# Feed-forward gate and up projections by one level of Strassen's algorithm, in a two-layer hybrid decoder step

## What was changed

Gate and up projections are no longer made tile by tile but in steps. A step makes 256 output features (two tiles) of gate or of up for all 520 positions, with all 1024 input features. The product of the weights A (transposed: 256 outputs x 1024 inputs) and the input B (1024 x 520) is cut in 2 x 2 blocks: A11 ... A22 of 128 outputs x 512 inputs, B11 ... B22 of 512 inputs x 260 positions. Instead of eight block products there are seven, each of 4 calls of the same shape as before, in the order P1, P2, P5, P6, P3, P7, P4:

- weight sums, 128 x (4 x 128): S1 = A21 + A22, S3 = A11 - A21, S2 = S1 - A11, S4 = A12 - S2
- input sums, 128 x (4 x 260), once per layer: T1 = B12 - B11, T3 = B22 - B12, T2 = B22 - T1, T4 = T2 - B21
- products: P1 = A11 B11, P2 = A12 B21, P3 = S4 B22, P4 = A22 T4, P5 = S1 T1, P6 = S2 T2, P7 = S3 T3
- output sums, 128 x 260: C11 = P1 + P2, U2 = P1 + P6, U5 = U2 + P5, C12 = U5 + P3, C22 = U5 + P7, U3 = U2 + P7, C21 = U3 - P4

There are 22 steps per layer, gate and up in turn. Each product takes the next of the eight PSUM banks, and waits for the reader of the product eight places before. All sums are made by VectorE; ScalarE copies P1 out of PSUM and applies Silu to the two tiles of a gate step. VectorE makes the weight sums of step q + 1 before it adds up the products of step q, and the weight sums of the first step between the mean and the reciprocal of the norm. The sums lie in `oaT`, `obT` and `ocT`, which are not in use in this block. The semaphores of the two norms, which had a set each, are shared (`norm_sum` and so on, with counts that go on), and so is the one of the down slabs. The ring, the transfers, the down projection and the final add stay.

```diff
-    t += [(("fg", 0), "act")]
-    for i in range(FT):
-        t += [(("fg", x), "act") for x in range(i + 1, FT)[:1]] + [(("fu", i), "dve")]
+    for i in range(FT // 2):
+        t += [(("fg", i), "act"), (("fu", i), "dve")]
...
-            return sem("ffn_down_slab"), int(d[0]) * 2 + int(d[1:]) // 8 + 1
+            return sem("st_product"), 6 * len(STEPS) + int(d[0]) * 2 + int(d[1:]) // 8 + 1
...
+        elif n in ("fg", "fu"):
+            key = (n, min(2 * int(d) + 1, FT // 2 - 1))
...
+    STEPS = [(n, i) for i in range(FT // 2) for n in ("fg", "fu")]
+    ORDER = ("P1", "P2", "P5", "P6", "P3", "P7", "P4")
+    LEFT = {"P1": "A11", "P2": "A12", "P3": "S4", "P4": "A22", "P5": "S1", "P6": "S2", "P7": "S3"}
+    RIGHT = {"P1": "B11", "P2": "B21", "P3": "B22", "P4": "T4", "P5": "T1", "P6": "T2", "P7": "T3"}
+    MADE_W = {"S1": 1, "S3": 2, "S2": 3, "S4": 4}
+    MADE_X = {"T1": 1, "T3": 2, "T2": 3, "T4": 4}
+    MADE_C = {"C11": 1, "U2": 2, "U5": 3, "C12": 4, "C22": 5, "U3": 6, "C21": 7}
+    LAST_READ = {"P2": "C11", "P5": "U5", "P6": "U2", "P3": "C12", "P7": "U3", "P4": "C21"}
+    def nth_product(q, prod):
+        return 7 * q + ORDER.index(prod)
+    def step_bank(q, prod):
+        return bank[nth_product(q, prod) % 8][:, 0:HA]
+    def step_slab(q):
+        n, i = STEPS[q]
+        return f"{n}{i // 2}"
+    def weight_block(q, name):
+        m, j = int(name[1]) - 1, int(name[2]) - 1
+        col = 2 * P * (STEPS[q][1] % 2) + m * P
+        return slab_view(step_slab(q))[:, 4 * j:4 * j + 4, col:col + P]
+    def input_block(x, name):
+        j, n = int(name[1]) - 1, int(name[2]) - 1
+        return x[:, 4 * j:4 * j + 4, n * HA:(n + 1) * HA]
+    def products_done(q, prod):
+        return 6 * q + ORDER.index(prod) + 1
+    def wait_product(eng, q, prod):
+        if prod == "P4":
+            wait_proj(eng, STEPS[q])
+        else:
+            eng.wait_ge(sem("st_product"), products_done(q, prod))
+    def product(pe, q, prod, wsum, x, xsum, made=None):
+        n, a, b = nth_product(q, prod), LEFT[prod], RIGHT[prod]
+        if n >= 8:
+            q0, prod0 = (n - 8) // 7, ORDER[(n - 8) % 7]
+            if prod0 == "P1":
+                pe.wait_ge(sem("st_kept"), q0 + 1)
+            else:
+                pe.wait_ge(sem("st_sums"), 7 * q0 + MADE_C[LAST_READ[prod0]])
+        if a[0] == "S":
+            pe.wait_ge(sem("st_weights"), 4 * q + MADE_W[a])
+            a = wsum(q, a)
+        else:
+            a = weight_block(q, a)
+        if b[0] == "T":
+            pe.wait_ge(sem("st_inputs"), MADE_X[b])
+            b = xsum(b)
+        else:
+            b = input_block(x, b)
+        for k in range(4):
+            if made:
+                pe.wait_ge(*normed(made, "h", k + 1))
+            last = pe.matmul(step_bank(q, prod), a[:, k, :], b[:, k, :], start=(k == 0), stop=(k == 3))
+        last.then_inc(sem("proj_done" if prod == "P4" else "st_product"), 1)
+    def weight_sums(dve, q, wsum):
+        s_, v = slab_ready(step_slab(q))
+        dve.wait_ge(s_, v)
+        if q >= 2:
+            wait_product(dve, q - 2, "P7")
+        done = sem("st_weights")
+        dve.tensor_tensor(wsum(q, "S1"), weight_block(q, "A21"), weight_block(q, "A22"), ALU.add).then_inc(done, 1)
+        dve.tensor_tensor(wsum(q, "S3"), weight_block(q, "A11"), weight_block(q, "A21"), ALU.subtract).then_inc(done, 1)
+        dve.wait_ge(done, 4 * q + MADE_W["S1"])
+        dve.tensor_tensor(wsum(q, "S2"), wsum(q, "S1"), weight_block(q, "A11"), ALU.subtract).then_inc(done, 1)
+        dve.wait_ge(done, 4 * q + MADE_W["S2"])
+        dve.tensor_tensor(wsum(q, "S4"), weight_block(q, "A12"), wsum(q, "S2"), ALU.subtract).then_inc(done, 1)
+    def input_sums(dve, x, xsum):
+        done = sem("st_inputs")
+        dve.tensor_tensor(xsum("T1"), input_block(x, "B12"), input_block(x, "B11"), ALU.subtract).then_inc(done, 1)
+        dve.tensor_tensor(xsum("T3"), input_block(x, "B22"), input_block(x, "B12"), ALU.subtract).then_inc(done, 1)
+        dve.wait_ge(done, MADE_X["T1"])
+        dve.tensor_tensor(xsum("T2"), input_block(x, "B22"), xsum("T1"), ALU.subtract).then_inc(done, 1)
+        dve.wait_ge(done, MADE_X["T2"])
+        dve.tensor_tensor(xsum("T4"), xsum("T2"), input_block(x, "B21"), ALU.subtract).then_inc(done, 1)
+    def add_products(dve, q, name, dst, a, prod, op=ALU.add, made=None):
+        wait_product(dve, q, prod)
+        if made:
+            dve.wait_ge(sem("st_sums"), 7 * q + MADE_C[made])
+        dve.tensor_tensor(dst, a, step_bank(q, prod), op).then_inc(sem("st_sums"), 1)
...
+    PER_NORM = {"sum": KT, "sq": KT, "ms": 1, "rt": 1, "h": KT}
+    def normed(tag, what, n):
+        return sem(f"norm_{what}"), n + (PER_NORM[what] if tag == "ffn" else 0)
...
-        SGF = [sp8.take(TA) for _ in range(2)]
+        sums_w, sums_x, spc = Space(flat(oaT)), Space(flat(obT)), Space(flat(ocT))
+        WSUM = {(i, x): sums_w.take(4, P) for i in range(2) for x in ("S1", "S2", "S3", "S4")}
+        XSUM = {x: sums_x.take(4, HA) for x in ("T1", "T2", "T3", "T4")}
+        USUM = {x: spc.take(HA) for x in ("U1", "U2", "U5", "U3")}
+        GATE = spc.take(2, TA)
...
-                def ffn_gate(i):
-                    w, cs = open_slab(pe, f"fg{i // 4}"), slice((i % 4) * P, (i % 4 + 1) * P)
-                    proj_T(pe, ("fg", i), lambda k: w[:, k, cs], hT, made="ffn_h" if i == 0 else None)
-                def ffn_up(i):
-                    w, cs = open_slab(pe, f"fu{i // 4}"), slice((i % 4) * P, (i % 4 + 1) * P)
-                    proj_T(pe, ("fu", i), lambda k: w[:, k, cs], hT)
-                ffn_gate(0)
-                for i in range(FT):
-                    if i + 1 < FT:
-                        ffn_gate(i + 1)
-                    ffn_up(i)
-                pe.wait_ge(sem("proj_read_dve"), dve_reads(("fu", FT - 1)))
+                for q in range(len(STEPS)):
+                    open_slab(pe, step_slab(q))
+                    product(pe, q, "P1", wsum, hT, xsum, made="ffn" if q == 0 else None)
+                    if q == 0:
+                        pe.wait_ge(*normed("ffn", "h", KT))
+                    for prod in ORDER[1:]:
+                        product(pe, q, prod, wsum, hT, xsum)
+                pe.wait_ge(sem("proj_read_dve"), dve_reads(STEPS[-1]))
...
-                            last.then_inc(sem("ffn_down_slab"), 1)
+                            last.then_inc(sem("st_product"), 1)
             def _(act):
-                for i in range(FT):
-                    wait_proj(act, ("fg", i))
-                    if i >= 2:
-                        act.wait_ge(sem("proj_read_dve"), dve_reads(("fu", i - 2)))
-                    act.activation(two(SGF[i % 2]), both(proj_pair(("fg", i))), ACT.Silu
-                                   ).then_inc(sem("proj_read_act"), 1)
+                for q, (n, i) in enumerate(STEPS):
+                    wait_product(act, q, "P1")
+                    if q:
+                        act.wait_ge(sem("st_sums"), 7 * (q - 1) + MADE_C["U2"])
+                    act.activation(USUM["U1"], step_bank(q, "P1"), ACT.Copy).then_inc(sem("st_kept"), 1)
+                    if n == "fg":
+                        act.wait_ge(sem("st_sums"), 7 * q + MADE_C["C12"])
+                        act.activation(GATE[:, 0, :], GATE[:, 0, :], ACT.Silu)
+                        act.wait_ge(sem("st_sums"), 7 * q + MADE_C["C21"])
+                        act.activation(GATE[:, 1, :], GATE[:, 1, :], ACT.Silu).then_inc(sem("proj_read_act"), 1)
             def _(dve):
                 norm_mean(dve, "ffn", ms8)
+                weight_sums(dve, 0, wsum)
                 norm_dve(dve, own, "ffn", ms8, "ffn")
-                for i in range(FT):
-                    wait_proj(dve, ("fu", i))
-                    dve.wait_ge(sem("proj_read_act"), act_reads(("fg", i)))
-                    dve.tensor_tensor(two(FA[:, i, :]), both(proj_pair(("fu", i))), two(SGF[i % 2]), ALU.mult
-                                      ).then_inc(sem("proj_read_dve"), 1)
+                dve.wait_ge(*normed("ffn", "h", KT))
+                input_sums(dve, hT, xsum)
+                for q, (n, i) in enumerate(STEPS):
+                    if q + 1 < len(STEPS):
+                        weight_sums(dve, q + 1, wsum)
+                    dst = GATE if n == "fg" else FA[:, 2 * i:2 * i + 2, :]
+                    dve.wait_ge(sem("st_kept"), q + 1)
+                    add_products(dve, q, "C11", dst[:, 0, 0:HA], USUM["U1"], "P2")
+                    add_products(dve, q, "U2", USUM["U2"], USUM["U1"], "P6")
+                    add_products(dve, q, "U5", USUM["U5"], USUM["U2"], "P5", made="U2")
+                    add_products(dve, q, "C12", dst[:, 0, HA:TA], USUM["U5"], "P3", made="U5")
+                    if n == "fu":
+                        dve.wait_ge(sem("proj_read_act"), act_reads(("fg", i)))
+                        dve.wait_ge(sem("st_sums"), 7 * q + MADE_C["C12"])
```

(38 more changed lines are left out.)

## What the kernel has to compute

```python
h = rms_norm(x, lw['norm_ffn'])
x = x + (jax.nn.silu(h @ lw['w_ffn_gate']) * (h @ lw['w_ffn_up'])) @ lw['w_ffn_down']
```

## Where the time went without the edit

| | us |
|---|---|
| median of 3 runs | 4003.81 |
| lowest and highest | 3995.88 to 4007.74 |
| the profiled execution | 4007.07 |
| its span, from the first to the last instruction | 4005.4 |
| mean granted TensorE clock in it | 0.95 |

### Profiler output for the unedited kernel

The page is one execution under the profiler, slowest core; times in us unless marked ns, Lnnn a source line. Parts: engine busy times, 40 slices in busy tenths (PEclk is TensorE's granted clock), DMA queues, the critical chain, the costliest instruction groups (busy, mean ns, idle before and its releaser), DMA issues. The chain is left out here.

```text
span 4005.4 us, 46856 instructions
## 1 busy us (share of the span) xinstructions
PE 3709.7 (93%) x18922; PEld 2902.9 (72%) x18922; DVE 1160.8 (29%) x2551; ACT 742.9 (19%) x1520; POOL 285.4 (7%) x396
## 2 busy tenths in 40 slices
PE   6899898989789999999988988989987999999999
PEld 5767765655568887888877677555554888878887
DVE  4715513566300011000055164235652000110001
ACT  2313222156100000000032132221651000000000
POOL 0000011034200000000000000100441000000000
PEclk9999987989899999999999998979899999999999
DMA  3121352220632121122122105512216222211121
GB/s 139 45 75 36 107 159 95 74 96 4 188 119 81 63 84 63 64 74 90 37 98 66 63 28 138 161 61 84 86 48 206 74 84 63 84 64 63 63 100 38
DMA packets 222167, 336.95 MB, mean 84 GB/s; under 512 B 56614, under 2 KB 122386, under 8 KB 217210
## 3 DMA queue, kind: packets, MB, share of 16 engines
q1 hardware_dynamic: 204474, 281.91, 21.8%
q0 software_dynamic: 8064, 43.00, 3.1%
q10 hardware_dynamic: 9408, 8.98, 0.7%
HBM read 313.50 MB, written 37.10 MB: 88 GB/s over the span
## 5 line engine op out<-in xcount | busy, mean ns | idle before, releaser
L367 PE MATMUL pair<-hT,ring 128*128 128x260 f32 (+1 forms) x6464 | 1457.9, 387 | 61.5 <-PEq L1315 25.1
L367 PEld LDWEIGHTS pair<-hT,ring 128*128 128x128 f32 (+1 forms) x6464 | 1237.9, 192 | 269.1 <-issue 65.4
L382 PE MATMUL pair<-ring,hT 128*128 128x512 f32 (+2 forms) x800 | 311.8, 556 | 5.5 <-PEq L1158 5.5
L2492 PE MATMUL pair<-arena,ring 128*128 128x260 f32 x1408 | 309.1, 383 | 1.8 <-DVE arena L2518 1.8
L2492 PEld LDWEIGHTS pair<-arena,ring 128*128 128x128 f32 x1408 | 267.4, 190 | 43.5 <-DVE arena L2518 2.5
L382 PEld LDWEIGHTS pair<-ring,hT 128*128 128x128 f32 (+1 forms) x800 | 151.8, 212 | 153.3 <-issue 152.8
L2450 DVE TENSOR_TENSOR arena<-pair,arena 128x520 f32<-128x520 f32 x48 | 33.6, 700 | 625.5 <-PE pair L367 625.5
L2518 DVE TENSOR_TENSOR arena<-pair,arena 128x520 f32<-128x520 f32 x44 | 30.8, 700 | 583.6 <-PE pair L367 583.6
L2014 POOL TENSOR_SCALAR arena<-arena 128x128 f32<-128x128 f32 (+3 forms) x256 | 152.1, 610 | 509.0 <-DVE arena L1973 509.0
L1425 PE MATMUL pair<-arena 128*128 128x512 f32 (+1 forms) x320 | 157.3, 578 | 6.8 <-DVE arena L1538 6.8
L1879 ACT ACTIVATE arena<-arena 128x128 f32<-128x128 f32 (+3 forms) x256 | 141.4, 553 | 62.9 <-DVE arena L1933 60.9
(11 more groups left out here) (351 smaller groups left out, 3934.8 us busy)
## 6 DMA issues: line engine op xcount, KB each, us to landing
ring<-in_w_in_dram SPq DMA_DIRECT2D x38, 2048.0 KB, 8.6
ring<-in_w_ffn_gate_dram SPq DMA_DIRECT2D x10, 2048.0 KB, 7.8
ring<-in_w_ffn_up_dram SPq DMA_DIRECT2D x10, 2048.0 KB, 8.4
ring<-in_w_ffn_down_dram SPq DMA_DIRECT2D x8, 2048.0 KB, 8.0
out_s_win_kv_dram<-in_cache_win_kv_dram SPq DMA_DIRECT2D x2, 8176.0 KB
arena<-in_cache_slc_kv_dram SPq DMA_DIRECT2D x88, 128.0 KB, 3.0
ring<-in_cache_slc_kv_dram SPq DMA_DIRECT2D x84, 128.0 KB, 2.2
ring<-in_w_in_dram SPq DMA_DIRECT2D x64, 128.0 KB, 2.8
```

The costliest lines, as they stand in the source:

```text
L367: last = pe.matmul(pair[o][0:m, half, 0:HA], lhs(k), rhs[:, k, half * HA:(half + 1) * HA], start=(k == 0), stop=(k == nk - 1))
L382: last = pe.matmul(big[0:rows, 0:w], hT[:, k, tt * P:tt * P + rows], slab[:, k, 0:w], start=(k == 0), stop=(k == KT - 1))
L2492: last = pe.matmul(pair[m][:, half, 0:HA], w[:, k, m * P:(m + 1) * P], FA[:, r + k, half * HA:(half + 1) * HA], start=(r + k == 0), stop=( ...
```

## Measured

New time over old: 0.9828, so faster.

The changed kernel takes 3933.9 us (median of 4 runs, 3930.3 to 3938.8) beside 4005.8 for the kernel before (4 runs, 3995.9 to 4009.6): a ratio of 0.9828, 95% interval 0.9814 to 0.9841. The forecast was 3934. The profiled execution took 3938.8 with a span of 3937.2, 68.2 less than the span before.

A forecast was written before the change was run, and what follows sets the result against it. TensorE's matmul calls were taken to bound the gate and up stage. Savings of 36.2 and 35.1 us less 2 x 0.5 make 70.3; 4007.1 becomes 3936.8, and 3.3 less for the median gives 3934, range 3924 to 3950.

The forecast's parts named there:

- The calls: Gate and up stage: 616 calls in place of 704 at 0.438 us each, 38.6 us less per layer.
- The boundaries, and a busy VectorE beside TensorE: Gate and up stage: a product boundary each 4 calls, and TensorE slowed by busy VectorE, both taken at zero.
- that rival: Gate and up stage: an unhidden weight load, 0.19 us, at each of 220 added boundaries, 42 us, giving 3976; chance 0.04.
- VectorE's load: Gate and up steps: VectorE works 13.7 us in a pair of steps of 24.5, 56%, hidden beside TensorE.
- The table load: ScalarE in the steps: should copy and Silu want different tables, 1.28 us per load, some 5 of 24.5, hidden.
- The transfers: SyncE's weight slabs, which VectorE now awaits too: landing takes 8.4 us, 3.9 are spare, costed at nothing.
- The end: Between last matmul and down projection: block C21 comes before the last multiply, 0.5 us more per layer.
- The start: First step of the stage: reciprocal 1.7 us late, low clock charged 0.5 us, wait for T2 0.3 us.
- Sum: Both layers' stages: 36.2 + 35.1 - 2 x 0.5 = 70.3 us less, giving 3934.
- the clock: Gate and up stage: short gaps let the clock fall, a call costs 0.877, 4204 with half of them so; chance 0.03.
- VectorE as the bound: Pairs of steps: VectorE's operations take twice their rows, 27.4 us per pair, 63 us over, giving 3997; chance 0.03.
- The rival of small waits in each step: Each gate or up step: a sum or bank comes 0.3 us late, 13 us in all, giving 3947; chance 0.07.

The follow-up runs named there:

- the alternating halves: Kernel before, with a gate or up tile's 16 calls going by half in groups of 4, four bank changes per tile, not two: 4002.7 us, ratio 0.9991.

## Looking back

### Why the prediction was right

- *The calls.* 88 per layer at 0.438 us, 77.2 us in all: step spacing 12.275 us as said, and the doubled P1 gives the tile spacing of before back.
- *The boundaries, and a busy VectorE beside TensorE.* Both were taken at zero from the earlier trace rows; both are zero (the alternating halves; no idle time in 144 us with VectorE at 50%). The prediction has the old rhythm wrong, though: a tile fills two banks, so the kernel before changed bank every 3.5 us, not every 7. Counted as changes of bank, 308 - 176 = 132 are added and not 220, and that rival's price was 25 us, not 42.
- *VectorE's load.* Foretold 56% of a pair of steps, measured 48% (126.4 of 262 us). Sums that do not wait for one another start 0.60 us apart though each lasts 0.68, and I had counted 0.72 for all; an add of a product lasts 0.42, counted as 0.46.
- *The table load.* There is one per layer for copy and Silu together; that bound was not needed.
- *The transfers.* No wait for a slab appears anywhere in the stage.
- *The end.* 0.5 us per layer foretold, 1.34 - 0.88 = 0.46 measured.
- *The start* is the step that was mis-sized, in two terms with opposite signs. The reciprocal is 1.2 us late, not 1.7, again because the sums overlap. The low clock costs 2.1 and 2.2 us up to the start of the fifth product, not 0.5: in both layers it came back after the second product only, where the earlier trace rows let me expect it 3.3 to 5.5 us after the first matmul. It took 8.6 us in the first layer. The upper bound I gave, 2 us, was just passed. The wait for T2 that I had charged (0.3) did not occur, because the third product itself was late.
- *Sum.* The stages were to win 35.7 and 34.6 us with the end included; they won 34.8 and 33.6, 2.0 less in all. That the median still fell on the forecast is partly luck: outside the two intervals the profiles of this case differ by up to 16 us (3356 to 3372).

Of the rivals, the clock is refuted for this pattern by the run on two banks, where even a 1 us gap in each step left it at 1.00. The Trainium skill's section on psum-queue depth-cycling ("TensorE: Matmul & The Clock Gate") does not describe what happens here. VectorE as the bound exists, but at more than twice the work. After waits of 3 us, which within the steps only the run on four times the sums has, it was low at times. The rival of small waits in each step came true with two banks only.

### What to carry to other kernels

Where, as here, TensorE is the bound for hundreds of microseconds at full clock with VectorE nearly idle, each block product saved is worth its calls. The sums cost nothing while VectorE's total stayed below TensorE's time per repetition and the banks let a product's reader be four products late; with two banks the whole gain was gone. Price the start of such a stage by itself: sums that stand ahead of the norm, and inputs that must be complete before the second product, cost more here than all steady work; place the first weight sums where VectorE waits anyway, and let the products follow the input tile by tile.

### What the runs showed of the hardware that I had not expected

- After the idle time TensorE's clock came back at different moments of the same start, even in the two layers of one execution: with the start as in the changed kernel, the third product began 17.2 us after the norm's sum in eight layers of five profiles and 15.4 us in the two others (one layer each of the runs on four banks and on sums after the adds). It is worth 1.3 to 1.9 us of the interval.
- A wait that really stops TensorE costs more than the idle time of its matmuls and less than that of its weight loads: 1.31 us per step for 1.06 and 1.47 with two banks.
- Operations on VectorE that do not wait for one another overlapped by about 0.08 us (0.68 long, 0.60 apart; eight tiles of h of 0.75 in 5.46).
